# A decoder layer on eight cores: a later wait for the output weights, sample values spread over three tiles, later up-weight loads, and two down-projection tiles side by side

**Trace summary.** The page is one execution under the profiler, slowest core; times in us unless marked ns, Lnnn a source line. Parts: engine busy times, 40 slices in busy tenths (PEclk is TensorE's granted clock), DMA queues, the critical chain, the costliest instruction groups (busy, mean ns, idle before and its releaser), DMA issues.

```text
span 1826.5 us, 28839 instructions; the slowest of 8 cores (1808.2 to 1826.5 us)
## 1 busy us (share of the span) xinstructions
PE 1484.4 (81%) x8940; PEld 807.8 (44%) x8940; DVE 813.1 (45%) x1605; ACT 622.3 (34%) x1220; POOL 481.0 (26%) x685
## 2 busy tenths in 40 slices
PE   3489797889788978997576877777676999999997
PEld 2255454545444544554343434333332444545453
DVE  4255666656666567656333443534321141313140
ACT  4334253344333443442334454433320131213130
POOL 2132223213322242323613334341410201110102
PEclk8698998999899999998888989887887999999999
DMA  7763224222602252449652706394698201111100
GB/s 168 172 127 99 84 52 82 69 71 65 109 32 79 91 85 50 119 104 176 155 102 45 187 13 143 101 179 77 132 177 145 70 23 64 47 41 47 64 24 35
DMA packets 105771, 169.13 MB, mean 93 GB/s; under 512 B 7636, under 2 KB 59860, under 8 KB 105624
## 3 DMA queue, kind: packets, MB, share of 16 engines
q0 software_dynamic: 36496, 61.94, 21.9%
q1 hardware_dynamic: 69128, 105.36, 18.1%
HBM read 182.54 MB, written 46.66 MB: 125 GB/s over the span
## 4 chain that ended last, share of the span: by engine, by line
PE 56%; DMA 10%; DVE 10%; issue 10%; ACT 6%; POOL 4%; another core or an unknown queue 1%; DVEq 1%; POOLq 0%; SPq 0%; ACTq 0%
PE ps L484 17%; PE ps L2177 13%; PE ps L2093 10%; PE ps L1460 4%; DMA t<-w_dn 2%; DMA t<-xp 2%; PE ps L489 2%; DMA xscr<-t 2%; PE ps L1490 2%; DVE t L910 2%; PE ps L1445 1%; PE ps L1529 1%; DVE t L950 1%; POOL t L1994 1%; DMA t<-cmv 1%
## 5 line engine op out<-in xcount | busy, mean ns | idle before, releaser
L484 PE MATMUL ps<-t 128*128 128x256 bf16 (+1 forms) x2720 | 460.6, 323 | 0.0
L484 PEld LDWEIGHTS ps<-t 128*128 128x128 bf16 x2720 | 266.1, 100 | 155.6 <-issue 29.6
L2177 PE MATMUL ps<-t 128*128 128x512 bf16 x1088 | 240.9, 384 | 16.1 <-DMA t<-w_dn 16.1
L2093 PE MATMUL ps<-t 128*128 128x384 bf16 (+1 forms) x1280 | 241.6, 352 | 9.8 <-POOLq L78 9.6
L1165 POOL TENSOR_SCALAR t<-t 128x1 f32<-128x1 f32 (+1 forms) x140 | 30.1, 215 | 698.6 <-ACT t L2193 396.2
L2093 PEld LDWEIGHTS ps<-t 128*128 128x128 bf16 x1280 | 126.1, 99 | 123.4 <-issue 17.1
L2177 PEld LDWEIGHTS ps<-t 128*128 128x128 bf16 x1088 | 107.3, 99 | 148.6 <-issue 23.1
L1219 POOL TENSOR_TENSOR t<-t 128x512 f32<-128x512 f32 x64 | 82.5, 1289 | 304.8 <-DVE t L964 304.1
L2113 DVE SCALAR_TENSOR_TENSOR t<-ps,t 128x384 bf16<-128x384 f32 (+1 forms) x160 | 97.4, 611 | 139.2 <-ACT t L2105 125.4
L811 ACT ACTIVATE t<-ps 128x512 f32<-128x512 f32 x136 | 80.5, 592 | 205.6 <-PE ps L484 204.3
L2105 ACT ACTIVATE t<-ps 128x384 bf16<-128x384 f32 (+1 forms) x160 | 85.2, 533 | 158.2 <-PE ps L2093 119.6
(11 more groups left out here) (161 smaller groups left out, 1937.0 us busy)
## 6 DMA issues: line engine op xcount, KB each, us to landing
t<-xp SPq DMA_DIRECT2D x32, 512.0 KB, 6.0
t<-w_inh POOLq DMA_DIRECT2D x8, 2048.0 KB, 18.6
xscr<-t SPq DMA_DIRECT2D x17, 512.0 KB, 5.8
t<-xscr SPq DMA_DIRECT2D x17, 512.0 KB, 3.8
t<-sgla SPq DMA_DIRECT2D x16, 512.0 KB, 8.1
oglas<-t SPq DMA_DIRECT2D x16, 512.0 KB, 3.1
t<-sret SPq DMA_DIRECT2D x16, 512.0 KB, 7.4
orets<-t SPq DMA_DIRECT2D x16, 512.0 KB, 3.4
```

The lines of the kernel that those rows point to most:

```text
L484: mm = pe.matmul(out=bank(b)[:, off:off + w], lhsT=m.hT[:, k, c0 + i * 128:c0 + (i + 1) * 128], rhs=sl[:, k, w0:w0 + w], start=(k == 0), s ...
L2093: mm = pe.matmul(out=bank(up_bank(b, r))[:, 0:128 * T].rearrange("p (i t) -> p i t", i=T), lhsT=w[:, k, (f % 4) * 128:(f % 4) * 128 + 128] ...
L2177: mm = pe.matmul(out=PSD[2 + n % 2][:, hf * 512:(hf + 1) * 512], lhsT=t3.uT[:, f, i * 128:(i + 1) * 128], rhs=w_dn_piece(f // 4)[:, f % 4, ...
```

**Timings so far.**

| what | value |
|---|---|
| time, median of three | 1842.53 us (1842.02 to 1842.66) |
| the profiled execution | 1828.09 us |
| its span, slowest core (core 7) | 1826.5 us |
| spans of the eight cores | 1808.2 to 1826.5 us |
| mean granted TensorE clock, all cores | 0.913 to 0.919 |
| TensorE matmul (PE) busy | 1484.4 us, 81% of the span |
| VectorE (DVE), ScalarE (ACT), GpSimd (POOL) busy | 813.1, 622.3, 481.0 us |
| L2177 down-projection matmuls | 1088, 240.9 us |
| L2193 square of a down tile on ScalarE | 1024 ns each |
| L2208 scaled copy of a down tile on VectorE | 1284 ns each |

**Computes.**

```python
def cross_attn(h, mem_k, mem_v, w_xq, w_xo):
    q = (h @ w_xq).reshape(B, L, XA_HEADS, XA_DH)
    s = jnp.einsum('blhd,bmhd->bhlm', q, mem_k).astype(jnp.float32) * (XA_DH ** -0.5)
    p = jax.nn.softmax(s, axis=-1).astype(h.dtype)
    o = jnp.einsum('bhlm,bmhd->blhd', p, mem_v).reshape(B, L, D_MODEL)
    return o @ w_xo

def layer(...):
    m, s_gla_new, s_ret_new = mixer_block(rmsnorm(x, g_pre_mix), ...)
    x = x + rmsnorm(m, g_post_mix)
    x = x + rmsnorm(cross_attn(rmsnorm(x, g_pre_xa), mem_k, mem_v, w_xq, w_xo), g_post_xa)
    hf = rmsnorm(x, g_pre_ffn)
    x = x + rmsnorm(jnp.square(jax.nn.relu(hf @ w_up)) @ w_down, g_post_ffn)
```

**Patch.** There are four edits. TensorE's wait for the output weights (`ld_w[1](12)`) moves from ahead of the first query projection to the first output tile of block 0. The sample values of block 3 go 3, 3 and 2 behind tiles (3, 0), (3, 1) and (3, 2), in place of 4 and 4 behind the first two. The up-weights are issued at other places of GpSimd's stream: 3 and 4 behind tile (2, 2) in place of ahead of (2, 0); 5 and 6 behind (3, 0) and its value loads in place of ahead of it; 0 to 2 behind (3, 3) in place of (3, 2). In MLP block 0 the down-projection takes tiles 0 and 1 together, with one pass over the weight pieces, into both accumulators.

```diff
-    SEQ_V = [[(0, 1, 2), (3, 4, 5), (6, 7), ()], [(8, 9, 10, 11), (12, 13, 14, 15), (), ()]]
+    SEQ_V = [[(0, 1, 2), (3, 4, 5), (6, 7), ()], [(8, 9, 10), (11, 12, 13), (14, 15), ()]]
@@ xo(t)
             if i == 0:
                 pe.wait_ge(*a_pv(b, 6))
                 pe.wait_ge(*d_pv(b, 7))
+                if b == 0:
+                    pe.wait_ge(*ld_w[1](12))
@@ pe_tail, ahead of the loop over blocks
-        pe.wait_ge(*ld_w[1](12))
@@ after_out(t)
-            if t == (3, 2):
-                pool.wait_ge(*p_pv("s", 15))
+            if t == (2, 2):
+                pool.wait_ge(*p_mm("mo", 3, 3))
+                load_up(3)
+                load_up(4)
+            if t == (3, 0):
+                load_up(5)
+                load_up(6)
+            if t == (3, 3):
                 for f in range(3):
                     load_up(f)
@@ pool_tail, loop over blocks
-                if b == 2:
-                    pool.wait_ge(*p_mm("mo", 3, 3))
-                    load_up(3)
-                    load_up(4)
-            else:
-                pool.wait_ge(*p_xq(3, 7))
-                load_up(5)
-                load_up(6)
@@ pe_ffn
-            for i in range(T):
+            if b == 0:
+                for f in range(32):
+                    pe.wait_ge(*d_up(b, f))
+                    if f % 4 == 0:
+                        pe.wait_ge(*ld_dn[f // 4]("all"))
+                    for i in range(2):
+                        for hf in range(2):
+                            mm = pe.matmul(out=PSD[2 + i][:, hf * 512:(hf + 1) * 512], lhsT=t3.uT[:, f, i * 128:(i + 1) * 128],
+                                           rhs=w_dn_piece(f // 4)[:, f % 4, hf * 512:(hf + 1) * 512], start=(f == 0), stop=(f == 31))
+                        if f == 31:
+                            mm.then_inc(*p_dn.up(i))
+                n = 2
+            for i in range(2 if b == 0 else 0, T):
```

More of the change, by code:

```diff
@@ L2174, in pe_ffn @@
                             pe.wait_ge(*d_up(b, f))
-                            if b == 0 and f % 4 == 0:
-                                pe.wait_ge(*ld_dn[f // 4]("all"))
                         mm = pe.matmul(out=PSD[2 + n % 2][:, hf * 512:(hf + 1) * 512], lhsT=t3.uT[:, f, i * 128:(i + 1) * 128],
```

**Effect.**

| | before | after |
|---|---|---|
| time, median | 1842.6 us | 1826.05 us |
| ratio, 95% interval | | 0.99 (0.9859 to 0.9941) |
| the profiled execution | 1828.09 us | 1820.83 us |
| its spans, core by core | 1808.2, 1816.5, 1812.1, 1822.0, 1812.3, 1822.0, 1815.9, 1826.5 | 1785.0, 1796.0, 1815.1, 1819.3, 1800.8, 1791.9, 1797.9, 1802.1 |

The kernel is about 1% faster, a little under half of what was forecast, and the measured time lies outside the range. Executions in which a whole die ran at a much lower clock (one of the four behind the 1826.05 us, with 1911.04 us; the median of the other three is 1824.9 us) are left out of every comparison that follows, and where a profiled one was such, only its other die is read.

What follows compares the result with a forecast made beforehand. The prediction took TensorE to bound the kernel's tail, its breaks being waits for transfers. Its terms, 18 + 8 - 2 + 11 = 35 us, took 1842.5 to about 1808 us, with 1799 to 1820 us eight times in ten.

Steps and rivals of the forecast that it cites:

- The wait for the output weights: Before block 0's query projections: moving TensorE's 19.79 us wait to the first output tile lets them start earlier, gaining 18 us.
- Two down tiles side by side: MLP block 0 down-projection: most of the 16.1 us weight wait goes, accumulator refill costs about 4 us; net gain 11 us.
- The sample values: Mixer blocks 2 and 3: half of TensorE's 17.2 us wait for value rows goes, a gain of 8 us.
- The late up-weights: Last tile before the phase barrier: three up-weight issues, 2.73 us of GpSimd, lie on the path; a cost of 2 us.
- The strongest way to a slower end: Late up-weights delay last stores and down-weights; barrier and down-projection wait some 20 us more each; about 1850 us; slower 0.02.

**Why the prediction was half right.**

The forecast was 1808 us, 35 us less than before, as a sum of four terms; the measured median fell from 1842.6 to 1826.05 us. The direction and the two large terms were right: 18 us for a later wait for the output weights and 11 us for two down-projection tiles side by side.

The stretch from the first matmul of the mixer output to TensorE's last one shows what each edit did, since every core can be compared there. It took 944.6 us before and 923.9 us after, 20.7 less. The main cause of the gain is two removed waits: with the late wait for the output weights and the two down tiles alone it took 913.8 us, 30.8 less, where 29 were forecast. The sample values spread over three tiles added 5.5 us (8 forecast). The main cause of the missing half is the later issue of the up-weights: without it the stretch took 908.3 us, so it cost 15.6 us where 2 were forecast. The 4 us between 20.7 in this stretch and 16.5 in the medians are open; they may be the clock of two cores, of which the last but one item speaks.

- **The wait for the output weights, 18 us.** Right in mechanism, too large at the end. The stretch from the sample projection to the queries went from 30.3 to 13.9 us, and the sample keys queued behind the weights did not take it back; but with this edit alone the stretch to TensorE's end is 11.9 us shorter.
- **Two down tiles side by side, 11 us net.** Right in mechanism, too small. The wait for down-weights fell from 16.1 to 3.5 us on the slowest core, the refill of both accumulators, forecast as 4 us, measured 3.4, and the down-projection of block 0 fell from 78.1 to 62.5 us; alone the edit was worth 12.3 us. (The forecast read 2.5 us from a row of the tail, which run from rstd to the residual add and not to the scaled copy; with the square's 1.02 us they make 3.5.)
- **The sample values, 8 us.** Too large, and partly another mechanism. The waits for them fell from 16.3 to 13.4 us in the median core. The step that failed is that an output tile in between would hide the landing: the last two value loads can only be issued behind the add of tile (3, 0), and on the slowest core TensorE still waits 4.9 us for one of them and 3.5 for the other. With the up-weights issued at their old places these waits were 13.2 us, so the up-weights in the queue were not their price in sum. The larger part of what the edit was worth is a wait at the barrier shorter by 4.1 us, which the forecast did not have: with two sequences behind tile (3, 2) that tile ends earlier ahead of the barrier, and so do the up-weight loads issued behind it.
- **The late up-weights, 2 us.** This is the step that was wrong. It was priced by the 2.73 us that three issues take on GpSimd; the landing of what they load was put at nothing, and of the seven pieces that the edit moves four were not priced at all. What counts is that GpSimd's drain ahead of the barrier before the MLP (the instruction with which an engine ends its phase) ends only 1.6 us after GpSimd's own last load has landed, on every core of all eight profiled executions. The barrier was already waiting for that drain before (20.5 us of drain on the slowest core, a 7.1 us wait of TensorE in the median core), and the row that said so, a barrier wait put down to GpSimd's queue, was read as the path of the last tile. With the last piece issued 1.3 us ahead of the drain in place of 14.8, the loads hold the barrier to 17.0 us. With pieces 0 to 2 alone put back the wait is 12.0 us, because 5 and 6 still stood in front of them; with all seven put back it is 2.3 us, and VectorE ends it. So the edit added 10 us to the wait of the kernel before and hid 5 more that the other edits would have taken off it.
- **The clock of two cores, not foreseen.** In the profiled execution after, two neighbouring cores were granted 0.79 to 0.82 of the clock from 680 to 840 us (the dip), in mixer code that the change leaves alone, and began the tail some 20 us late; they set the time, while the other six ended 12 to 30 us earlier than before. In five more rounds of the kernel after four of six executions had such a pair (1819.0 to 1822.7 us) and two had not (1797.7 and 1801.0 us), and the three executions of 1820.8 to 1827.2 us that make the measured time all had it. The kernel before, beside the five rounds, had it in four of seven (1838.5 to 1844.7 against 1827.7 to 1830.5 us). So the change does not make it, and it moves either median by 10 to 20 us. The forecast subtracted waits of a profiled execution without the dip (1828.09 us) from a median of 1842.5 us, and did not ask where 14 us between the two lay. That the dip fills those 14 us fits the numbers but is not shown, since the clocks of the cores in those executions are not known; nor is it known what brings it on. That the kernel after goes below 1808 us without the dip does not bear the forecast out: the kernel before goes down as well, and the two then lie 27 to 33 us apart.
- **The strongest way to a slower end** (late loads push the stores and the down-weights behind them, and the barrier and the down-projection wait some 20 us more each) did not come. The last stores had landed by 1332.0 us in both traces, 4 us behind the start of VectorE's drain in both, and TensorE waited less for the down-weights than before. The barrier wait did grow, by 10 us, but for the landing of the up-weights themselves.

**What to carry to other kernels.**

Ahead of a barrier, what an engine has in flight counts like work on that engine: look for the drain's row, see which of its loads lands last, and issue those early (behind the barrier would be the other way; it was not tried here). Moving a large load later frees nothing if something ahead of its first use waits for it anyway, as the barrier did here: 17.0 us of wait in place of 2.3. And when the measured time and the profiled one lie about one per cent apart, compare the cores' spans and clocks first: a gain on six cores can vanish behind two.

**What the runs showed of the hardware.**

- GpSimd's drain waited for its own outstanding loads: it ended 1.64 us after the last one landed, on all 64 cores of eight profiled executions (for example at 1336.1, 1342.9, 1327.3 and 1305.1 us, after landings at 1334.5, 1341.2, 1325.7 and 1303.5). SyncE's drain took 7 to 12 ns, behind waits for its own transfers.
- The time from issue to landing of a 1024 KB up-weight piece grew with what GpSimd had issued shortly ahead of it: 24 to 34 us for the last of three (before, after, and with all pieces at their old places), 39 to 45 us for the last of three with two value loads and two more pieces issued within the 15 us ahead.
- Two neighbouring cores of a die had a granted clock of 0.79 to 0.82 for 160 us while the other cores at the same work were granted 0.96 to 1.00. The Trainium skill, "TensorE: Matmul & The Clock Gate", section "Seeing it yourself", names a peak-current limit that sets a whole die to 81.2% of the clock. The level agrees with the rows; here it held two cores of the die and not all four.
